# PV seven units behind the score product, with eight exponential buffers and a dynamic DMA scratch of 8 KB

## What was changed

PV follows seven units behind instead of five, and there are eight exponential buffers in four pairs: two pairs of their own, two in `rs_pair`. Everything that is tied to the lag moves with it: the evacuation of a query block's output, its transpose and its copy come two units later, and seven PVs instead of five are left for behind the first K job of the next head. The arena grows by 2048 words (8 KB) in each partition, and the dynamic DMA scratch is set to 8192 bytes where it was not given before. The mask and bias products stay two units behind. 72 is a multiple of 8, so the buffer of a unit follows from its number in the head alone.

```diff
-ARENA_WORDS = 20272
+ARENA_WORDS = 22320
-PVLAG = 5
+PVLAG = 7
-    nc = bass.Bass("TRN2", target_bir_lowering=False)
+    nc = bass.Bass("TRN2", target_bir_lowering=False, dynamic_dma_scratch_size=8192)
-    PP = [ar.alloc([128, 1024], BF16)] + [rs_pair.bitcast(BF16)[:, i * 1024:(i + 1) * 1024] for i in range(2)]
-    PT = [PP[i // 2][:, (i % 2) * 512:(i % 2 + 1) * 512] for i in range(6)]
+    PP = [ar.alloc([128, 1024], BF16) for _ in range(2)] + [rs_pair.bitcast(BF16)[:, i * 1024:(i + 1) * 1024] for i in range(2)]
+    PT = [PP[i // 2][:, (i % 2) * 512:(i % 2 + 1) * 512] for i in range(8)]
 def pv(h, ui):
-            P = PT[u % 6]
+            P = PT[u % 8]
 # act_attn, unit
-                    act.activation(out=PT[u % 6][:, 0:w], in_=PS[RB[("u", u)]][:, 0:w],
+                    act.activation(out=PT[u % 8][:, 0:w], in_=PS[RB[("u", u)]][:, 0:w],
 def mask_mul(h, x):
-                P = PP[(x // 2) % 3].rearrange("p (u r t) -> p u r t", u=2, r=2)
+                P = PP[(x // 2) % 4].rearrange("p (u r t) -> p u r t", u=2, r=2)
-                P = PT[x % 6].rearrange("p (r t) -> p r t", r=2)
+                P = PT[x % 8].rearrange("p (r t) -> p r t", r=2)
 def bias_mul(h, x):
-            P = PT[(72 * h + x) % 6]
+            P = PT[x % 8]
```

More of the change, by code:

```diff
@@ L730, in act_attn @@
                 if n == 0 and s_ < 2:
-                    act.activation(out=PT[u % 6][:, 0:w], in_=PS[RB[("u", u)]][:, 0:w], func=AF.Exp,
+                    act.activation(out=PT[u % 8][:, 0:w], in_=PS[RB[("u", u)]][:, 0:w], func=AF.Exp,
                                    bias=vm[:, 0, 0:1]).then_inc(S["a_exp"], 1)
                 else:
-                    act.activation(out=PT[u % 6][:, 0:w], in_=PS[RB[("u", u)]][:, 0:w],
+                    act.activation(out=PT[u % 8][:, 0:w], in_=PS[RB[("u", u)]][:, 0:w],
                                    func=AF.Exp).then_inc(S["a_exp"], 1)
```

## The computation

```python
def moba_attention(q, k, v, rel_table):        # 8 heads, S = 4096, Dh = 128
    # a query attends to its own block of 256 (causal) and to the 3 fully past
    # blocks with the largest q . mean(k over the block)
    gate = jnp.einsum('bhqd,bhnd->bhqn', qc, kmean)      # -inf for blocks not past
    _, sel = lax.top_k(gate, 3)
    lp = einsum(qc, kb[sel]) * scale + bias_p             # selected past blocks
    lo = einsum(qc, k_own) * scale + table[bucket]        # own block, causal
    p = softmax(concatenate([lo, lp]))
    return p_own @ v_own + p_past @ v_selected
# x + merge(hgrn2_mix(...), moba_attention(...)) @ w_out, then
# x + (silu(h2 @ w_ffn_gate) * (h2 @ w_ffn_up)) @ w_ffn_down
```

## Baseline

| what | value |
|---|---|
| time, median of 3 (range) | 1946.49 us (1945.64 to 1947.63) |
| the profiled execution: time, span of its slowest core | 1945.61 us, 1944.1 us |
| spans of the 8 cores | 1935.2 to 1944.1 us |
| PE, DVE, ACT, POOL busy | 92%, 56%, 53%, 23% |
| chain that ended last | PE 66%, DVE 13%, issue 9%, ACT 5%, DMA 4%, POOL 2% |
| loads of w_in, 256 KB each, by the software queue | 72, 5.7 us from issue to landing |
| software queue: packets, MB, share of 16 engines | 79472, 42.48 MB, 17.1% |

### Its profile

The page is one execution under the profiler, slowest core; times in us unless marked ns, Lnnn a source line. Parts: engine busy times, 40 slices in busy tenths (PEclk is TensorE's granted clock), DMA queues, the critical chain, the costliest instruction groups (busy, mean ns, idle before and its releaser), DMA issues.

```text
span 1944.1 us, 44887 instructions; the slowest of 8 cores (1935.2 to 1944.1 us)
## 1 busy us (share of the span) xinstructions
PE 1780.4 (92%) x15053; PEld 1132.3 (58%) x15232; DVE 1095.1 (56%) x2476; ACT 1035.6 (53%) x2012; POOL 442.8 (23%) x662
## 2 busy tenths in 40 slices
PE   4668998998999989989989998999998999999999
PEld 3446767767767777677677674444444444444444
DVE  3557868868778678587687693111155333333111
ACT  5777878778778778687777783111143111111000
POOL 4332312323223223132223222332231111110000
PEclk9789999999999999999999998999999999999999
DMA  9212303212113023032122225332196774430333
GB/s 249 98 55 58 68 5 69 55 21 73 34 37 89 2 55 71 2 70 56 20 64 44 34 65 85 44 43 24 21 245 167 93 85 51 44 33 12 109 111 106
DMA packets 138685, 129.66 MB, mean 67 GB/s; under 512 B 70528, under 2 KB 111584, under 8 KB 138464
## 3 DMA queue, kind: packets, MB, share of 16 engines
q0 software_dynamic: 79472, 42.48, 17.1%
q1 hardware_dynamic: 58992, 84.30, 14.6%
HBM read 152.19 MB, written 17.02 MB: 87 GB/s over the span
## 4 chain that ended last, share of the span: by engine, by line
PE 66%; DVE 13%; issue 9%; ACT 5%; DMA 4%; POOL 2%; DVEq 1%; SPq 0%; ACTq 0%; POOLq 0%
PE ps L1431 8%; PE ps L1412 8%; PE ps L1407 8%; PE ps L466 5%; PE ps L491 5%; PE ps L604 4%; PE ps L658 3%; PE ps L1234 3%; PE ps L1230 3%; PE ps L1243 3%; PE ps L1238 3%; DVE arena L892 3%; PE ps L544 2%; PE ps L472 2%; DMA hT<-x_seq 2%
## 5 line engine op out<-in xcount | busy, mean ns | idle before, releaser
L734 ACT ACTIVATE arena<-ps 128x512 bf16<-128x512 f32 (+1 forms) x560 | 307.5, 590 | 53.4 <-PE ps L519 41.8
L544 PE MATMUL ps<-arena 128*128 128x129 bf16 x2240 | 218.5, 221 | 15.4 <-DVE arena L892 12.7
L544 PEld LDWEIGHTS ps<-arena 128*128 128x128 bf16 x2240 | 166.6, 98 | 42.8 <-issue 28.4
L1441 ACT ACTIVATE arena<-ps 128x512 f32<-128x512 f32 x88 | 52.4, 597 | 247.5 <-PE ps L1407 247.5
L515 PE MATMUL ps<-arena 128*128 128x256 bf16 x576 | 155.9, 272 | 25.4 <-ACT arena L734 9.6
L1102 POOL TENSOR_SCALAR arena<-arena 128x128 bf16<-128x128 f32 x256 | 108.7, 443 | 293.0 <-DVE arena L989 250.0
L892 DVE TENSOR_TENSOR arena<-arena 128x1024 bf16<-128x1024 bf16 x216 | 165.2, 766 | 18.0 <-DMA arena<-mask_d 10.8
L1407 PE MATMUL ps<-hT,arena 128*128 128x512 bf16 x692 | 166.6, 381 | 4.0 <-DVE ohgT L1452 3.3
L1412 PE MATMUL ps<-hT,arena 128*128 128x512 bf16 x688 | 164.8, 379 | 0.8
L1107 POOL TENSOR_TENSOR arena<-arena 128x512 f32<-128x512 f32 x64 | 96.2, 1503 | 240.5 <-DVE arena L1008 240.5
L1448 DVE SCALAR_TENSOR_TENSOR arena<-arena,ps 128x512 f32<-128x512 f32 x88 | 60.5, 688 | 153.6 <-ACT arena L1441 153.6
(11 more groups left out here) (187 smaller groups left out, 3485.9 us busy)
## 6 DMA issues: line engine op xcount, KB each, us to landing
arena<-mask_d SPq DMA_DIRECT2D x216, 128.0 KB, 3.1
arena<-w_in POOLq DMA_DIRECT2D x72, 256.0 KB, 5.7
attT<-x_seq SPq DMA_DIRECT2D x16, 512.0 KB, 5.0
ohgT<-x_seq SPq DMA_DIRECT2D x16, 512.0 KB, 5.4
hT<-x_seq SPq DMA_DIRECT2D x16, 512.0 KB, 10.4
out<-hT SPq DMA_DIRECT2D x16, 512.0 KB, 9.3
hT<-out SPq DMA_DIRECT2D x32, 256.0 KB, 3.1
out<-hT SPq DMA_DIRECT2D x32, 256.0 KB, 2.4
```

Source lines behind the costliest of these rows:

```text
L544: mm = pe.matmul(O[:, qi * 130:qi * 130 + 129], P[:, c:c + 128], Vaug[:, 2 * n + r_, 0:129], start=(n == 0 and r_ == 0 and qi == 0), stop= ...
L734: act.activation(out=PT[u % 6][:, 0:w], in_=PS[RB[("u", u)]][:, 0:w], func=AF.Exp).then_inc(S["a_exp"], 1)
```

## A guess before measuring

TensorE was taken to bound the attention. Of 14 us of PV waits removed, 7 would meet VectorE again and 3 go in the heads' openings: about 4 us won, 1942 us, range 1932 to 1951.

## On the chip

The edit hardly moved the run time (+0.41%).

The kernel with the change takes 1955.88 us (median), the kernel before in the same runs 1946.96 us. The ratio is 1.0041, with a 95% interval of 1.0028 to 1.0055: slower by about 8 us, where 4 us less was forecast. The two medians also count executions in which the cores of one die ran at a lower granted clock and took 2130 us or more; the ratio leaves those out. The profiled execution took 1955.83 us, its slowest core 1954.3 us.

A forecast was written before the change was run, and what follows sets the result against it.

The forecast's parts named there:

- TensorE sets the pace in the attention, at 931 of 1016 us busy: Between 174 and 1190 us TensorE bounds the kernel at 0.99 of its clock; its 85 us idle is left to win.
- The waits of PV behind the mask products go: TensorE idles 15.4 us before PV matmuls, 12.7 behind L892 in 29 pieces; nearly all was to go, 14 us.
- A unit costs TensorE 1.4 us, so two units are 2.8 us of slack: Two score matmuls of 0.27 us and four PV of 0.22; slack over three times the longest L892 wait, 0.8 us.
- VectorE takes half of it back at the next places, the norms (L883) and the recurrence: TensorE, now ahead, meets late VectorE again at L883 (6.8 us) and L989 (7.8 us); 7 of the 14 us lost.
- The opening loses 3 us, by the exponentials and the ring of three banks: Seven score products without PV open each head, 0.54 us each against a 0.59 us exponential; 8 x 2 x 0.2 = 3 us.
- The scratch costs nothing: The scratch feeds the software queue; its 256 KB weight loads land in 5.7 us, issued well ahead, so no cost.
- The way to a slower end: GpSimd blocks issuing weight loads; L1102 comes 1.2 us later per head, 10 us in all: 1952 us; slower given 0.16.

## Afterwards

### Why the prediction was wrong

The change made the kernel slower by 0.41% (1955.88 us against 1946.96, interval 0.28 to 0.55%); the prediction was 1942 us, faster by 0.2%.

**The step that failed** is the price of the delay at the start of a head, with what it was set against. The forecast was 14 us won, 7 of them taken back by VectorE and 3 lost in the heads' openings. Measured, nothing was won between units 20 and 71 of a head (48.63 us before, 48.70 after), and at unit 20 a head is 0.50 us behind although it still owes two PVs, which cost 0.43 us at its end: 0.93 us a head, 7.4 us in all, which is about the 7.5 us by which the attention became longer (1023.6 to 1031.1 us).

**The main cause.** In the opening of each head VectorE waits, in its program's order, for the first mask load. A copy, a store and a broadcast load take 5.4 us before and 5.3 us after (medians over heads and cores), though TensorE has less work beside them after than before. With lag seven TensorE has two PVs less to do in that time, the first block's evacuation comes behind that wait instead of ahead of it, and the PSUM bank of the mask transposes is asked for by unit 12 instead of 13. So TensorE waits 11.8 us for the second copy of the transposed masks over the eight heads, instead of 5.3 (2.4 us instead of 1.2 in one of them). With nothing changed but that VectorE makes the first mask products, and the bias products among them, one to three items later, so that the first evacuation and that mask copy no longer stand behind the mask load, the same kernel with lag seven took 1945.93 us, 0.9994 (0.9985 to 1.0003) of the time before. With lag seven in the first 14 units of a head only, it took 1956.51 us (1.0054); with lag five there and seven after it, 1945.13 us (1.0004). Putting the second mask transposes two units later, so that unit 12 doesn't need their bank (1.0042), or that and the first evacuation ahead of the mask product (1.0036), did not bring the time back, so no one of these is the cause alone; how the loss is shared among them stays open, and so does what the later mask products would do to a kernel with lag five.

Step by step:

- *TensorE sets the pace in the attention, at 931 of 1016 us busy.* Right; the loss lies there too, where the time went from 1023.6 to 1031.1 us.
- *The waits of PV behind the mask products go.* Right: 15.4 us of idle time before PV became 0.6.
- *A unit costs TensorE 1.4 us, so two units are 2.8 us of slack.* Wrong. The durations of overlapping matmuls were added up. In the timeline before, the score products of two units in a row start 0.46 us apart (309.77 and 310.23), and PV matmuls in a row start 57 ns apart (median), not 221. The Trainium skill, "TensorE: Matmul & The Clock Gate", section "Back-to-back issue gap", gives N/2.4 + 2.5 ns for a matmul without its weight load at the full clock, by which 129 columns are estimated at 56 ns, and about 81 ns at 128 columns for a stream of weight loads and matmuls. Each PV matmul here has a weight load of its own, and the trace shows the first of the two. Two units are 0.9 us of TensorE's work. It was still enough to clear waits of 0.8 us, and between units 20 and 71, where the recurrence's steps stand between, a unit takes 0.95 us, so that the two units gave some 1.9 us of time. But it shows how little work there is to cover 5.3 us of mask chain in the opening.
- *VectorE takes half of it back at the next places, the norms (L883) and the recurrence.* Wrong: all of it. And L883 is no norm: it is the copy of the transposed masks, the very place of the loss, so its 6.8 us of waiting stood in the prediction under another name. From unit 20 to unit 71 of a head, the kernel takes 48.63 us before and 48.70 after. The transposes' wait behind the evacuation rose from 4.1 to 11.7 us; with the transposes moved two units later from the third query block on it fell to 5.9 us and the time was 1.0060 of that before, so they were no bottleneck of their own. That VectorE's and ScalarE's results came when they had come before, and PV was only the first to ask for them, fits this, but no run shows it by itself. What limits the rate there was not settled.
- *The opening loses 3 us, by the exponentials and the ring of three banks.* A loss there was right, the mechanism was not, and the size was too small: by the count above it is 0.93 us a head, 7.4 us, instead of 3. The wait behind the exponentials went from 8.2 to 9.6 us only. The wait that grew is that behind the mask copy, 6.8 to 15.2 us. That each head waits for its masks could be read before: the mask product's group on the page had 10.8 us of idle time for mask loads in 7 pieces, about one a head.
- *Left out: the two PVs that are put off are made at the head's end.* They take 0.43 us per head there, some 3 us in all, which the opening, where TensorE waits anyhow, does not give back. By themselves they make no loss: the kernel with lag seven and the later mask products ends its heads with the same seven PVs and took 0.9994 of the time before.
- *The scratch costs nothing.* Nearly: alone it measured 1.0010 (1.0000 to 1.0020), and the lag put back alone left 1.0015 (1.0005 to 1.0025).
- *The way to a slower end was GpSimd held up by the small scratch, seen at its products L1102.* Right in the direction it warned of, wrong in the cause: TensorE's wait for them rose from 7.7 to 8.5 us, and lag five with the same scratch is 6.6 us faster in the attention (1024.5 us against 1031.1).

### What to carry to other kernels

A deeper software lag doesn't only give slack, it moves work: look where the start of each round runs on a fixed latency (here a mask that goes out and comes back by DMA), count the work that the lag takes out from under it, and count what is then flushed at the round's end without cover. Everything that hangs on the lag by its index moves too; on an in-order engine ask of each such operation which wait it now stands behind, because that is what the other engines inherit. Take the cost of pipelined matmuls from the distance of their starts, never from the sum of their durations.

### What the runs showed of the hardware

In one head of the kernel with the change, the PV that the first evacuation needs had ended at 306.2 us; VectorE idled 1.82 us for a mask load until it started the mask product at 309.21, and the evacuation, which stands behind that product, started at 309.82. VectorE did not let it pass. The Trainium skill, "Perfetto Trace Analysis", section "Tensor Engine Instruction (MATMUL, LD_WEIGHTS)", calls VectorE, ScalarE and GpSimd strictly first in, first out; the trace agrees.

TensorE also spent more time at the lower of its two levels. Before, a core spends 8.1 us of the attention there (mean of 8, without the last microseconds of the stage), after 17.5 us; in one head the granted clock was 0.52 in the 3.4 us after the wait of 2.41 us, and 1.00 in the same place before, after one of 1.20 us. At half speed the 9.4 us more cost at most 4.7 us. It doesn't make the loss by itself: with the first masks later the cores spent 14.5 us at the lower level and the time was that of before.
